# A decoder trunk's gated MLP: the value units' results stay in PSUM for the convolution, and the order of the steps around it

**Profile.** One profiled execution on the slowest core, in us unless ns is written; L12 is line 12 of the kernel. 1 busy time (PEld: TensorE's weight loads), 2 busy tenths in 40 slices (PEclk: granted clock), 3 DMA queues, 4 the chain that ended last, 5 costly groups with the idle time before them and its releaser, 6 DMA issues.

```text
span 1734.6 us, 27411 instructions
## 1 busy us (share of the span) xinstructions
PE 1671.5 (96%) x10513; PEld 1431.3 (83%) x10513; DVE 951.1 (55%) x1767; ACT 846.7 (49%) x1664; POOL 1033.6 (60%) x705
## 2 busy tenths in 40 slices
PE   9999999999997999899999999999999988999998
PEld 7888776888897998888888886778888888988886
DVE  3445665334398887831233457644244988788213
ACT  6326776445444544532353367755445354444322
POOL 4446776564357777765533567765534577877652
PEclk9999999999998999999999999999999999999999
DMA  6234012241321222232322331113413122232321
GB/s 220 73 114 135 26 27 60 76 155 49 109 74 57 91 98 74 86 124 98 116 90 97 103 122 48 27 38 115 141 61 98 49 73 98 74 97 72 124 97 73
DMA packets 101213, 154.42 MB, mean 89 GB/s; under 512 B 4396, under 2 KB 76380, under 8 KB 101084
## 3 DMA queue, kind: packets, MB, share of 16 engines
q1 hardware_dynamic: 98572, 147.16, 25.9%
q10 hardware_dynamic: 2512, 5.51, 0.9%
HBM read 150.56 MB, written 2.10 MB: 88 GB/s over the span
## 4 chain that ended last, share of the span: by engine, by line
PE 75%; DVE 15%; issue 6%; ACT 3%; POOL 2%; DVEq 0%; ACTq 0%; POOLq 0%
PE banks L2105 20%; PE banks L2107 20%; PE banks L2106 20%; PE banks L2420 4%; PE banks L2473 4%; PE banks L2449 4%; DVE conv L1946 3%; DVE w_sum L1981 1%; PE banks L2233 1%; DVE w_sum L1989 1%; DVE w_sum L1984 1%; DVE w_lo L1995 1%; DVE tok_sum L1961 1%; DVE tok_sum L1962 1%; DVE s_sum L1987 1%
## 5 line engine op out<-in xcount | busy, mean ns | idle before, releaser
L921 POOL TENSOR_TENSOR w_lo<-raw,w_hi 128x1024 fp32r<-128x1024 f32 (+2 forms) x190 | 463.4, 2459 | 406.7 <-ACT w_hi L1104 394.0
L1104 ACT ACTIVATE w_hi<-raw 128x1024 fp32r<-128x1024 f32 (+2 forms) x192 | 187.4, 1018 | 323.2 <-PE banks L2107 312.3
L2105 PE MATMUL banks<-w_hi,a_lo 128*128 128x512 f32 (+1 forms) x864 | 332.5, 385 | 0.1
L2107 PE MATMUL banks<-w_hi,a_hi 128*128 128x512 f32 (+1 forms) x864 | 330.1, 382 | 0.0
L2106 PE MATMUL banks<-w_lo,a_hi 128*128 128x512 f32 (+1 forms) x864 | 330.0, 382 | 0.0
L2105 PE MATMUL banks<-a_hi,w_lo 128*128 128x256 f32 (+1 forms) x768 | 246.1, 320 | 36.5 <-DVE banks L2012 26.4
L2107 PE MATMUL banks<-a_hi,w_hi 128*128 128x256 f32 (+1 forms) x768 | 243.1, 317 | 0.0
L2106 PE MATMUL banks<-a_lo,w_hi 128*128 128x256 f32 (+1 forms) x768 | 242.7, 316 | 0.0
L1000 POOL TENSOR_TENSOR w_lo<-w_sum,w_hi 128x512 fp32r<-128x512 f32 x108 | 165.3, 1544 | 97.5 <-DVE s_sum L1987 97.5
L2105 PEld LDWEIGHTS banks<-a_hi,w_lo 128*128 128x128 f32 x768 | 150.7, 196 | 49.3 <-issue 41.0
L2105 PEld LDWEIGHTS banks<-w_hi,a_lo 128*128 128x128 f32 x864 | 162.3, 188 | 32.7 <-issue 1.7
(11 more groups left out here) (322 smaller groups left out, 3603.3 us busy)
## 6 DMA issues: line engine op xcount, KB each, us to landing
raw<-in_ffn_w_up SPq DMA_DIRECT2D x44, 1024.0 KB, 5.1
raw<-in_ffn_w_down SPq DMA_DIRECT2D x20, 1024.0 KB, 4.9
raw<-in_w_in SPq DMA_DIRECT2D x19, 1024.0 KB, 5.0
raw<-in_x_wk SPq DMA_DIRECT2D x8, 1024.0 KB, 5.5
raw<-in_x_wv SPq DMA_DIRECT2D x8, 1024.0 KB, 4.8
raw<-in_x_wq SPq DMA_DIRECT2D x8, 1024.0 KB, 5.3
raw<-in_x_wo SPq DMA_DIRECT2D x8, 1024.0 KB, 4.9
raw<-in_cmp_wk SPq DMA_DIRECT2D x4, 1024.0 KB, 5.1
```

Of the source, the lines that this page charges most:

```text
L921: inc(pool.tensor_tensor(lo_half(u, half), raw_half(u, half), hi_half(u, half).bitcast(F32), ALU.subtract), lo_made, n)
L1104: inc(act.activation(hi_half(u, half), raw_half(u, half), ACT.Copy), hi_made)
L2105: pe.matmul(dst, st_lo, mv_hi, start=first, stop=False, skip_group_check=shared)
L2107: return pe.matmul(dst, st_hi, mv_hi, start=False, stop=last, skip_group_check=shared)
```

**Timings so far.**

| what | value |
|---|---|
| median of three runs | 1735.68 us (1734.83 to 1735.84) |
| the profiled execution's own time | 1736.33 us |
| its span | 1734.6 us |
| TensorE matmul busy | 1671.5 us, 96% |
| VectorE busy | 951.1 us, 55% |
| ScalarE busy | 846.7 us, 49% |
| GpSimd busy | 1033.6 us, 60% |
| granted TensorE clock, mean | 0.983 |

**Reference program.**

```python
def conv_ffn(h, w_up, conv_w, conv_b, w_down):
    u = h @ w_up
    a, b = u[..., :D_FF], u[..., D_FF:]
    a = lax.conv_general_dilated(a, conv_w[:, None, :].astype(a.dtype), window_strides=(1,),
                                 padding=[(CONV_WIDTH - 1, 0)], dimension_numbers=('NWC', 'WIO', 'NWC'),
                                 feature_group_count=D_FF) + conv_b
    return (jax.nn.gelu(a) * b) @ w_down
```

**Change tried.** Value units' results "11", "12", "21" and "22" used to be written to `gT` in SBUF, from where the three taps read them. Now they stay in PSUM, the two token halves of a column in two banks, as those of the gate units did before. The taps read both halves with one instruction and write 512 columns each, shifted by one and by two, into a `conv` that has two more columns behind. `make_11` is gone. `make_22` stands ahead of the sum s3 and of `columns(w - 1, 1)` on VectorE. ScalarE makes the high part of s4 ahead of that of s3, and the GELU of a pair's second column goes into the next unit's list. TensorE's wait for free banks of a value unit is for the convolution instead of for the copies into `gT`. A `memset` clears the pad once a layer. Offsets in SBUF move by 32 bytes.

```diff
-HI_PARTS = ("11", "s1", "s2", "12", "s3", "s4")
+HI_PARTS = ("11", "s1", "s2", "12", "s4", "s3")
...
-        conv = view("conv", [P, 3, S], F32, W)
...
+        conv = view("conv", [P, 3, S + 2], F32, W)
...
-        def tokens_done(w, name):
-
-            if w % 2:
-                return half_bank(w, name)
-            at = 256 * (name in ("c12", "c22"))
-            return gT[:, column(w, name in ("c21", "c22")), at:at + 256]
+        def column_bank(half, b):
+
+            return halves(banks[:, 2048 * half + 1024 * b:2048 * half + 1024 * b + 1024])[:, :, 0:256]
...
-                def make_11(w):
-
-                    wait_spent(act, l, w, "12")
-                    inc(act.activation(tokens_done(w, "c11"), half_bank(w, "c11"), ACT.Copy), made_11)
-
                 def tap(w, b):
 
                     f = column(w, b)
-                    if b == 0:
-                        act.wait_ge(made_11.sem, made_11.at(l, w // 2 + 1))
-                        act.wait_ge(made_12.sem, made_12.at(l, w + 1))
-                    else:
-                        act.wait_ge(made_21.sem, made_21.at(l, w + 1))
-                    inc(act.activation(conv[:, f % 3, :], gT[:, f, :], ACT.Copy, scale=vecs[:, 108 + f:109 + f]), tapped)
+                    done = made_21 if b else made_12
+                    act.wait_ge(done.sem, done.at(l, w + 1))
+                    inc(act.activation(halves(conv[:, f % 3, 0:S]), column_bank(0, b), ACT.Copy, scale=vecs[:, 108 + f:109 + f]), tapped)
...
                     if after_value:
                         tap(w - 1, 1)
+                    elif w:
+                        gelu_of(column(w - 1, 1))
                     if more:
                         for part in ("s1", "s2", "12"):
                             part_high(w + 1, part)
                     if after_value:
                         gelu_of(column(w, 0))
                     if more:
+                        part_high(w + 1, "s4")
                         part_high(w + 1, "s3")
-                    if after_value:
-                        gelu_of(column(w, 1))
-                    else:
-                        make_11(w)
-                    if more:
-                        part_high(w + 1, "s4")
                     if w in (10, 12, 14):
                         g_parts((w - 10) // 2)
+                gelu_of(NF - 1)
...
-                        src = banks[:, 1024 * (2 + b):1024 * (2 + b) + 1024].rearrange("p (i t) -> p i t", i=2)[:, :, 0:256]
-                        inc(dve.tensor_tensor(halves(gT[:, f, :]), halves(gel[:, f % 3, :]), src, ALU.mult), gT_done)
+                        inc(dve.tensor_tensor(halves(gT[:, f, :]), halves(gel[:, f % 3, :]), column_bank(1, b), ALU.mult), gT_done)
 
                 def conv_taps(f):
 
                     jp, b = divmod(f, 2)
-                    src = bank(up_bank(jp, 0) + b) if jp < 2 else gT[:, f, :]
                     cv = conv[:, f % 3, :]
                     wcol = lambda i: vecs[:, 64 + 22 * i + f:65 + 22 * i + f]
                     if jp < 2:
+                        src = bank(up_bank(jp, 0) + b)
                         wait_cols(dve, l, up_psum, 2 * jp, U_UP + 2 * jp, b)
                         if f >= 3:
                             dve.wait_ge(gelued.sem, gelued.at(l, f - 2))
-                        link(dve.tensor_scalar(cv, src, wcol(2), None, ALU.mult))
+                        link(dve.tensor_scalar(cv[:, 0:S], src, wcol(2), None, ALU.mult))
+                        link(dve.scalar_tensor_tensor(cv[:, 1:S], src[:, 0:S - 1], wcol(1), cv[:, 1:S], ALU.mult, ALU.add))
+                        inc(dve.scalar_tensor_tensor(cv[:, 2:S], src[:, 0:S - 2], wcol(0), cv[:, 2:S], ALU.mult, ALU.add), conved)
                     else:
+                        src = column_bank(0, b)
                         dve.wait_ge(tapped.sem, tapped.at(l, f - 3))
-                    link(dve.scalar_tensor_tensor(cv[:, 1:S], src[:, 0:S - 1], wcol(1), cv[:, 1:S], ALU.mult, ALU.add))
-                    inc(dve.scalar_tensor_tensor(cv[:, 2:S], src[:, 0:S - 2], wcol(0), cv[:, 2:S], ALU.mult, ALU.add), conved)
+                        second, third = (halves(cv[:, i:i + S]) for i in (1, 2))
+                        link(dve.scalar_tensor_tensor(second, src, wcol(1), second, ALU.mult, ALU.add))
+                        inc(dve.scalar_tensor_tensor(third, src, wcol(0), third, ALU.mult, ALU.add), conved)
...
-                    inc(dve.tensor_tensor(tokens_done(w, "c22"), half_bank(w, "c21"), keep_15[:], ALU.add), made_22)
+                    inc(dve.tensor_tensor(half_bank(w, "c22"), half_bank(w, "c21"), keep_15[:], ALU.add), made_22)
...
+                link(dve.memset(conv[:, :, S:S + 2], 0.0))
...
                     keep_fifth(w)
                     if w + 1 < SEVENS:
                         part_sum(w + 1, "s4")
+                    make_22(w)
+                    if w + 1 < SEVENS:
                         part_sum(w + 1, "s3")
                     if w:
                         columns(w - 1, 1)
-                    make_22(w)
...
                     if w < 2:
                         done, n = (conved, gT_done)[w], {"c11": 1, "c12": 2, "c21": 3}[name]
-                    elif w % 2:
-                        done, n = gT_done, column(w - 2, name == "c21") + 1
-                    elif name == "c11":
-                        done, n = made_11, w // 2
                     else:
-                        done, n = (made_12 if name == "c12" else made_21), w - 1
+                        done, n = (conved, gT_done)[w % 2], column(w - 2, name == "c21") + 1
                     pe.wait_ge(done.sem, done.at(l, n))
...
-                    if i == 0 and b == 0:
-                        pe.wait_ge(made_11.sem, made_11.at(l, SEVENS // 2))
-                        pe.wait_ge(made_21.sem, made_21.at(l, SEVENS - 1))
-                    elif i == 0 and b in (4, 6):
-                        pe.wait_ge(gT_done.sem, gT_done.at(l, NF - 1 if b == 4 else NF))
+                    if i == 0 and b % 2 == 0:
+                        done = gT_done if b >= 4 else conved
+                        pe.wait_ge(done.sem, done.at(l, NF if b % 4 else NF - 1))
```

More of the change, by code:

```diff
@@ L330, in build @@
         gain_row_ffn = view("gain_row_ffn", [P, D], F32, M)
-        W = region(32768)
+        W = region(32768 + 32)
         probT = view("probT", [P, 2, 2, S], F32, W)
@@ L346, in build @@
         xpT_lo = view("xpT_lo", [P, 2, 2, S], F32R, W + 24576)
-        conv = view("conv", [P, 3, S], F32, W)
-        gel = view("gel", [P, 3, S], F32, W + 3 * S * 4)
-        first_hi = view("first_hi", [P, 4, S], F32R, W + 6 * S * 4)
-        first_lo = view("first_lo", [P, 4, S], F32R, W + 10 * S * 4)
+        conv = view("conv", [P, 3, S + 2], F32, W)
+        gel = view("gel", [P, 3, S], F32, W + 3 * S * 4 + 32)
+        first_hi = view("first_hi", [P, 4, S], F32R, W + 6 * S * 4 + 32)
+        first_lo = view("first_lo", [P, 4, S], F32R, W + 10 * S * 4 + 32)
         stage = view("stage", [P, 5, P], F32, W)
         end = region(4096)
-        keep_1 = view("keep_1", [P, 2, 256], F32, W + 28672)
-        s4_sum = view("s4_sum", [P, 4, P], F32, W + 30720)
-        tok_sum = [view(f"tok_sum{i}", [P, 4, 256], F32, W + 6 * S * 4 + 4096 * i) for i in range(4)]
+        keep_1 = view("keep_1", [P, 2, 256], F32, W + 28672 + 32)
+        s4_sum = view("s4_sum", [P, 4, P], F32, W + 30720 + 32)
+        tok_sum = [view(f"tok_sum{i}", [P, 4, 256], F32, W + 6 * S * 4 + 32 + 4096 * i) for i in range(4)]
         tok_hi = [view(f"tok_hi{i}", [P, 4, 256], F32R, at) for i, at in enumerate((R, R + 8192, M + 4096))] + [a_hi[:, 0:4, 256:512]]
@@ L523, in build @@
             signal(n, SEVENS) for n in ("kept_1", "kept_16", "kept_15", "made_22", "made_21", "made_12"))
-        made_11 = signal("made_11", SEVENS // 2)
         tapped = signal("tapped", SEVENS)
@@ L1410, in gelu_of @@
                         act.wait_ge(gT_done.sem, gT_done.at(l, f - 2))
-                    inc(act.activation(gel[:, f % 3, :], conv[:, f % 3, :], ACT.Gelu_apprx_tanh,
+                    inc(act.activation(gel[:, f % 3, :], conv[:, f % 3, 0:S], ACT.Gelu_apprx_tanh,
                                        bias=vecs[:, 130 + f:131 + f]), gelued)
@@ L2017, in make_12 @@
                     dve.wait_ge(kept_16.sem, kept_16.at(l, w + 1))
-                    inc(dve.tensor_tensor(tokens_done(w, "c12"), half_bank(w, "c12"), keep_16[:], ALU.add), made_12)
+                    inc(dve.tensor_tensor(half_bank(w, "c12"), half_bank(w, "c12"), keep_16[:], ALU.add), made_12)
                 def make_21(w):
                     wait_spent(dve, l, w, "22")
-                    inc(dve.tensor_tensor(tokens_done(w, "c21"), half_bank(w, "c21"), keep_1[:, w % 2, :], ALU.add), made_21)
+                    inc(dve.tensor_tensor(half_bank(w, "c21"), half_bank(w, "c21"), keep_1[:, w % 2, :], ALU.add), made_21)
                 def columns(w, b):
```

**Effect.** The kernel now needs 1.7% less time.

The changed kernel takes 1706.45 us (median of four runs, 1705.8 to 1707.1) against 1735.76 us in the runs beside it: ratio 0.9831, interval 0.9814 to 0.9848, 29.3 us faster. The prediction was 1684 us with a range up to 1706, so the direction was right, little more than half of the forecast gain came, and the time lies 0.45 us outside the range. The profiled execution has a span of 1704.7 us. On the page, TensorE's idle time in front of the up projection's low x high matmuls fell from 36.5 to 13.7 us, and no engine's total says why it did not fall further.

What follows compares the result with a forecast made beforehand. The prediction held that TensorE should bound the seven-product units, at 20.2 us a pair instead of 23.74. Removing 16 x 3.6 = 57 us gave 1678 us; 6 us off the gain made it 1684 us, range 1674 to 1706 us.

Steps and rivals of the forecast that it cites:

- The stall: Each pair of seven-product units: TensorE waits for `make_22` behind both convolution taps, 16 times, 1.65 us each, 26.4 us in all.
- Its price: Wait for `make_22` plus the slower clock behind it: 3.6 us a pair, 16 x 3.6 = 57 us, giving 1678 us.
- The taps: VectorE's convolution taps: median 1.78 us from `gT`, 0.75 us from PSUM; VectorE sheds up to 4 us a pair.
- The feared case: Reading PSUM in two halves makes taps 1.8 us; TensorE waits 2.9 us for its bank: 1756 us; chance of slower 0.03.
- The allowance for VectorE and GpSimd: Seven-product units: VectorE's SBUF sums overlap GpSimd more, banks release later; 0.4 us a pair off the gain, 6 us.

**Why the prediction was right in direction and wrong in size.**

The change made the kernel 29.3 us faster (1735.76 to 1706.45 us, ratio 0.9831); 1684 us had been forecast, a gain of 52 us, with 1706 us as the end of the range. The main cause of the gain is the storage: VectorE's two convolution taps read PSUM instead of SBUF. With the storage changed alone (`make_11` gone with it) the kernel took 1692.25 us, 43.6 us less than before. The main cause of the shortfall is the new order: alone it made the kernel slower (1744.15 us, ratio 1.0042), and on top of the storage it costs 14.2 us.

**The stall: right. Its price: too high.** The prediction read one stall in each pair of units, TensorE waiting for `make_22` behind the two taps, with a slower clock behind it, 3.6 us a pair, and multiplied by 16 waits, 57 us. In the changed kernel nobody waits for `make_22`, and the granted clock in a pair is 1.00 (2.4 GHz) where its mean was 0.93. But the pair that it read does not stand for all 16. The kernel before, the 8 us behind the wait that ended at 605.02 us and behind that at 702.12 us, both waits 1.82 us long (length; busy time and instructions of TensorE, its weight loads, VectorE, ScalarE, GpSimd; granted clock, DMA share, GB/s):

```profile
605.02:613.02 8.00, 8.00 (x54) 8.00 (x55) 5.62 (x10) 3.88 (x8) 5.29 (x5) 0.79 0.38 128
702.12:710.12 8.00, 8.00 (x67) 8.00 (x68) 7.07 (x11) 4.11 (x9) 5.57 (x5) 1.00 0.38 129
```

Behind 11 of the 16 waits the clock was 0.79, a mean of the levels 1.2 and 2.4 GHz, and 54 matmuls were issued in 8 us; behind the other five it was 1.00 with 67. Two of those five waits were only 0.4 to 0.5 us long, three were 1.82 us; from one matmul's start to the next they lost 0.6 and 2.0 us. That makes 11 x 3.6 + 3 x 2.0 + 2 x 0.6 = about 47 us, an estimate from these rows, 10 us less than the 57. The 1678.25 us of the kernel in which GpSimd forms only half of its low parts looks like the full sum, but this is luck: between the first and the last `make_22` of the two layers that kernel took 343.8 us against 404.8 before, and it shed the waits for `keep_sixth` and `keep_fifth`, 8.7 us before, as well.

**The taps: right for each, too much in the sum.** Forecast at 0.75 us from PSUM, the first tap measured 0.737 to 0.754 us in all 36 cases and the second 0.751 to 0.754, against medians of 1.78 and 1.65 us from SBUF. In a pair of units all four together went from 5.85 to 2.99 us, so VectorE shed 2.9 us and not up to 4, as one tap of the four already took 0.75 us from SBUF. The feared case, slow taps that hold their banks, did not come.

**What takes the stall away: two changes named, not told apart.** The prediction named the new place of `make_22` first and the shorter taps second. With the storage alone `make_22` stays behind both taps, and still no one waits for it, because 1.5 us of taps stand there and not 3.5. With the order alone the stall goes too, but VectorE is busy 22.24 us of a 23.50 us pair and TensorE waits for the next results on VectorE's list.

**The allowance for VectorE and GpSimd: the step that failed.** The prediction saw that the sums would overlap GpSimd more and took 0.4 us a pair off, 6 us in all. A pair took 21.09 us, 0.93 us above TensorE's own 20.16 (168 matmuls at 0.12 us); for 16 pairs that is 15 us. VectorE's sums of weights had medians of 0.68, 0.69 and 0.69 us (s1, s2, s3) before and 1.44, 1.60 and 1.73 us after, beside GpSimd's low parts. So they took up what the taps had shed, and VectorE was busy 19.92 us of the shorter pair, against 19.16. The first two sums are as long with the storage alone; the third is the order's doing. GpSimd restarts when the s4 sum is ready. The s3 sum used to begin right behind the s4 sum, ahead of that restart, and took 0.69 us; the change puts `make_22` between them, so the s3 sum starts 0.11 us after GpSimd and takes 1.73 us. With the s3 sum put back right behind the s4 sum the kernel took 1698.63 us, 7.8 us less. With that sum left out a unit fell from 10.55 to 10.08 us, TensorE's own time, which shows that VectorE's list, not GpSimd's, set the pace. Each unit that also has a low part of g, the gate's result, on VectorE's list took 1.3 to 1.9 us more than its neighbours, three in each layer. The prediction has no term for them; the waits in them were there before, 6.9 us in six against 8.4.

**The end of the units: not in the prediction.** The last taps wait behind the last `make_22`, the last GELU waits 4.9 us for them, and the high parts of the first down weights stood behind that GELU. With these parts ahead of the GELU the kernel took 1699.29 us, 7.2 us less. This and the s3 sum, each measured by itself, are 15.0 us together, which covers the 14.2 us that the order costs over the storage alone. Whether they add exactly was not tried.

The price 10 us too high, the allowance 9 us too small and the 7.2 us at the end are 26 us, more than the 22 us that are missing. Other things went the other way, unpriced by the prediction, among them these: two waits of 2.50 us for `keep_sixth`, late in each layer, were followed by a granted clock of 0.79, and in the changed kernel they are 1.61 us with 1.00 behind them.

**What to carry to other kernels.**

When a stall is removed, add up the next engine's list again with the durations that its instructions have beside its busy neighbours, not the ones that they had in the stall. In this kernel it paid to put VectorE's instructions with two SBUF inputs into the gap that a data dependence gives GpSimd, and those with a PSUM input beside its work. Before one stall's price is multiplied, look at each of its occurrences. Moving a result ahead of ready work brought nothing here: with long taps the wait moved to the next results, and with short ones nobody waited for it. Try the parts of such a change one by one, and look at the last round of the loop, where what waited behind the moved instruction may open the next stage.

**What the runs showed of the hardware.**

- VectorE's sum of 128x512 f32, both inputs in SBUF, took 0.68 us while GpSimd was idle and also where it began 0.22 us before GpSimd's instruction (616.10 against 616.32 us, with the s3 sum put back), and 1.44 to 1.73 us where it began while GpSimd was at work. GpSimd's subtraction of the same size took 1.3 or 1.75 us. Which of VectorE's instructions pays changes with the order: as the s3 sum got 1 us shorter, the low part of "22" got 0.9 us longer in one unit (0.73 to 1.61 us).
- A tap that reads two 256-column pieces from two PSUM banks in one instruction takes what one from a single bank does, 0.746 us against 0.750.
- The granted clock did not react to each wait alike. Before the change 11 of 14 waits of 1.82 us for `make_22` were followed by a clock of 0.79 over the next 8 us, the other three (ended at 702.12, 1418.47 and 1562.32 us) by 1.00. In the changed kernel waits of 1.3 to 1.6 us at 656 to 704 us left it at 1.00, the wait of 1.75 us that began at 728 us too, and the like wait of 1.75 us at 1573 us brought it down. These are the window rows behind the two waits of the changed kernel:

```profile
728.00:736.00 8.00, 5.99 (x28) 4.53 (x27) 3.08 (x5) 4.98 (x7) 5.57 (x4) 1.00 0.38 133
```

```profile
1570.00:1580.00 10.00, 7.99 (x42) 6.57 (x41) 5.12 (x8) 5.15 (x7) 5.21 (x4) 0.83 0.24 74
```
